# Modulation weights taken in k-slices of 2048 columns, and one low part made a step sooner

## The diff under test

The sixteen later modulation units are now two groups of eight. A group covers 2048 columns, a unit of it one k-slice of 128 rows by those 2048 columns. Its four blocks of 512 columns go to the four groups of 32 partitions of bank 6, and the eight units add up there. So a group is copied to SBUF once, at steps c = 4 and c = 8, and turned into columns by four products whose right side picks two columns of each 32 from the identity. Apart from this, VectorE makes the low part of the last differential tile (q = 4) in the same attention step as ScalarE's high part; that of the others stays one step behind.

```diff
         if s <= 16:
-            units.append(("ada", 4 + (s - 1) // 2, (s - 1) % 2))
+            units.append(("ada", (s - 1) // 8, (s - 1) % 8))
...
         def unit_src(i):
             kind, c, u = units[i]
+            if kind == "ada":
+                return w_ada[:, u, 2048 * (c + 1):2048 * (c + 2)], UNIT
...
                     if kind == "ada":
-                        sp.wait_ge(ada_mm, 2 * c + u + 1)
+                        sp.wait_ge(ada_mm, 8 + 8 * c + u + 1)
...
             def ada_later(s):
-                n = units.index(("ada", 4 + (s - 1) // 2, (s - 1) % 2))
+                b, k = (s - 1) // 8, (s - 1) % 8
+                n = units.index(("ada", b, k))
                 pe.wait_ge(raw_in[n % RAW_MIX], 16 * (n // RAW_MIX + 1))
-                ada_piece(4 + (s - 1) // 2, (s - 1) % 2, raw(n % RAW_MIX))
+                if k == 0:
+                    pe.wait_ge(mod_part, 4 + b)
+                for x in range(4):
+                    ins = pe.matmul(bank(6)[32 * x:32 * x + 32, 0:512], cs3[:, k, :], raw(n % RAW_MIX)[:, x, :], start=(k == 0), stop=(k == 7))
+                ins.then_inc(ada_mm, 1)
+
+            def ada_quarter_columns(b):
+
+                pe.wait_ge(ada_ev, 4 + b + 1)
+                picked = ident[:, :].rearrange("p (q r) -> p q r", r=32)[:, :, 0:2]
+                for j in range(4):
+                    ins = pe.matmul(bank(6)[:, 8 * j:8 * j + 8].rearrange("p (q s) -> p q s", s=2), arow[:, j * P:(j + 1) * P], picked, start=True, stop=True)
+                ins.then_inc(ada_col, 1)
...
-                        if u == 1 and i == 0:
-                            ada_columns(3 + c)
+                        if u == 1 and i == 0 and c % 4 == 0:
+                            ada_quarter_columns(c // 4 - 1)
...
+            def ada_quarter_evacuate(b):
+                ve.wait_ge(ada_mm, 8 + 8 * (b + 1))
+                ve.wait_ge(ada_col, 4 + b)
+                ve.tensor_copy(arow[:, :], bank(6)).then_inc(ada_ev, 1)
+
+            def ada_quarter_modulation(b):
+                ve.wait_ge(ada_col, 4 + b + 1)
+                c = 16 * (b + 1)
+                ve.tensor_tensor(mc[:, c:c + 16, :].rearrange("p (q j) s -> p q j s", j=4), bank(6)[:, 0:32].rearrange("p (j q s) -> p q j s", j=4, q=4),
+                                 vT[:, 16 + c:32 + c].rearrange("p (q j) -> p q j", j=4).unsqueeze(3).broadcast_to([P, 4, 4, 2]), ALU.add).then_inc(mod_part, 1)
...
-                if c:
-                    ada_evacuate(3 + c)
+                if c in (4, 8):
+                    ada_quarter_evacuate(c // 4 - 1)
...
-                if c:
-                    ada_modulation(3 + c)
+                if c in (4, 8):
+                    ada_quarter_modulation(c // 4 - 1)
...
-            ve.wait_ge(mod_part, 12)
+            ve.wait_ge(mod_part, 6)
...
-                for q in flush.get(i - 1, []):
-                    attention_lo(ve, q)
+                for q in flush.get(i - 1, []) + flush.get(i, []):
+                    if q == NT - 1 and q in flush.get(i, []) or q != NT - 1 and q in flush.get(i - 1, []):
+                        attention_lo(ve, q)
```

More of the change, by code:

```diff
@@ L405, in unit_src @@
             kind, c, u = units[i]
+            if kind == "ada":
+                return w_ada[:, u, 2048 * (c + 1):2048 * (c + 2)], UNIT
             w = 256 if (kind, c) == ("in", 4) else 512
             col = {"in": [QA, KA, VA, QB, KVB] + [GA + 512 * j for j in range(4)]}.get(kind, [512 * j for j in range(12)])[c]
-            m = {"ada": w_ada, "in": w_in, "pa": w_pa, "pb": w_pb, "out": w_out}[kind]
+            m = {"in": w_in, "pa": w_pa, "pb": w_pb, "out": w_out}[kind]
             return m[:, 4 * u:4 * u + 4, col:col + w], w
@@ L745, in load_unit @@
                 src, w = unit_src(n)
-                sp.dma_start(raw(n % RAW_MIX)[:, :, 0:w], src).then_inc(raw_in[n % RAW_MIX], 16)
+                slot = raw_mix[:, n % RAW_MIX * UNIT:(n % RAW_MIX + 1) * UNIT] if w == UNIT else raw(n % RAW_MIX)[:, :, 0:w]
+                sp.dma_start(slot, src).then_inc(raw_in[n % RAW_MIX], 16)
             load_unit(0)
@@ L1473, in ada_piece @@
                 if u == 0 and a >= 2:
-                    pe.wait_ge(mod_part, a - 1 if a < 4 else a)
+                    pe.wait_ge(mod_part, a - 1)
                 for x in range(4):
```

## The program it belongs to

```python
def adaln(cvec, w_ada, b_ada):                       # w_ada: (1024, 6 * 1024)
    m = (jax.nn.silu(cvec) @ w_ada + b_ada)[..., None, :]
    return jnp.split(m, 6, axis=-1)

# for each of the two token sets, with its own conditioning vector
sh1, sc1, g1, sh2, sc2, g2 = mod
h = rms_norm(x, p['g_pre_mix']) * (1 + sc1) + sh1
qa, ka, va, qb, kb, vb, ga, gb = split_projection(h, p['w_in'])
...
oa = diff_attention(...)      # 5 tiles of 128 queries x 4 heads
ob = ...                      # windowed attention, 5 tiles
x = x + g1 * rms_norm(merge_branches(oa, ob, ga, gb, p), p['g_post_mix'])
return channel_sublayer(x, sh2, sc2, g2, p)          # 32 experts, 2 per token
```

## Where the time went without the edit

| | before |
|---|---|
| median of 3 runs | 1110.23 us |
| the profiled execution's own time | 1109.77 us |
| its span in the profile | 1108.0 us |
| TensorE busy | 993.3 us (90%), 5551 products |
| VectorE busy | 356.0 us (32%) |
| ScalarE busy | 284.6 us (26%) |
| mean granted TensorE clock | 0.96 |
| transfers of `raw_mix<-in_w_ada` | 16 of 1024 KB, median 6.8 us from issue to landing |
| packets under 8 KB | 48050 of 73334 |

### Its profile

One profiled execution on the slowest core, in us unless ns is written; L12 is line 12 of the kernel. 1 busy time (PEld: TensorE's weight loads), 2 busy tenths in 40 slices (PEclk: granted clock), 3 DMA queues, 4 the chain that ended last, 5 costly groups with the idle time before them and its releaser, 6 DMA issues. The chain is left out here.

```text
span 1108.0 us, 14004 instructions
## 1 busy us (share of the span) xinstructions
PE 993.3 (90%) x5551; PEld 593.1 (54%) x5551; DVE 356.0 (32%) x640; ACT 284.6 (26%) x539; POOL 145.8 (13%) x234
## 2 busy tenths in 40 slices
PE   4899999999988889999995999997799998767976
PEld 2677778777766767888873333332233333222322
DVE  3554034121358888554185010000000000000007
ACT  4233214312357766212360100000000100000014
POOL 2123213000011220200031010000000110000002
PEclk9999999999969999999995999998899999888998
DMA  9733525444560022643376999999999999999994
GB/s 355 268 114 129 153 97 193 171 159 162 197 220 1 1 96 77 239 129 127 148 306 218 418 416 421 420 421 420 420 422 420 420 421 420 421 421 420 422 420 182
DMA packets 73334, 301.60 MB, mean 272 GB/s; under 512 B 8044, under 2 KB 14317, under 8 KB 48050
## 3 DMA queue, kind: packets, MB, share of 16 engines
q1 hardware_dynamic: 62064, 271.07, 61.8%
q0 software_dynamic: 11040, 29.54, 7.7%
q10 hardware_dynamic: 162, 0.05, 0.0%
HBM read 283.34 MB, written 25.33 MB: 279 GB/s over the span
## 5 line engine op out<-in xcount | busy, mean ns | idle before, releaser
L1459 PE MATMUL psum<-w_hi,act_hi 128*128 128x512 f32 (+1 forms) x480 | 187.4, 390 | 1.5 <-ACT rows L1235 1.4
L1461 PE MATMUL psum<-w_hi,act_lo 128*128 128x512 f32 (+1 forms) x480 | 183.0, 381 | 0.0
L1460 PE MATMUL psum<-w_lo,act_hi 128*128 128x512 f32 (+1 forms) x480 | 182.7, 381 | 0.0
L1869 PE MATMUL psum<-rows_ring,expert_x_columns 128*64 128x512 f32 (+1 forms) x488 | 119.0, 638 | 11.2 <-DMA rows_ring<-in_w_e 10.5
L1869 PE MATMUL psum<-weights_ring,expert_x_columns 128*64 128x512 f32 (+1 forms) x456 | 124.3, 616 | 5.2 <-DMA rows_ring<-in_w_e 4.8
L1390 ACT ACTIVATE expert_y<-psum 128x512 f32<-128x512 f32 x18 | 10.8, 598 | 420.1 <-PE psum L1880 420.1
L1459 PEld LDWEIGHTS psum<-w_hi,act_hi 128*128 128x128 f32 x480 | 90.2, 188 | 30.8 <-issue 14.2
L1461 PEld LDWEIGHTS psum<-w_hi,act_lo 128*128 128x128 f32 x480 | 90.2, 188 | 17.8
L2003 DVE TENSOR_TENSOR w_lo<-raw_mix,w_hi 128x2048 fp32r<-128x2048 f32 (+1 forms) x24 | 52.8, 2202 | 145.5 <-ACT w_hi L1130 145.5
L1460 PEld LDWEIGHTS psum<-w_lo,act_hi 128*128 128x128 f32 x480 | 90.4, 188 | 16.1
L1869 PE MATMUL psum<-raw_mix,expert_x_columns 128*64 128x512 f32 (+1 forms) x272 | 75.6, 618 | 3.8 <-DMA raw_mix<-in_w_e 1.3
(11 more groups left out here) (363 smaller groups left out, 1368.5 us busy)
## 6 DMA issues: line engine op xcount, KB each, us to landing
rows_ring<-in_w_e SPq DMA_DIRECT2D x71, 1024.0 KB, 27.5
weights_ring<-in_w_e SPq DMA_DIRECT2D x63, 1024.0 KB, 27.2
raw_mix<-in_w_e SPq DMA_DIRECT2D x36, 1024.0 KB, 26.8
raw_mix<-in_w_in SPq DMA_DIRECT2D x16, 1024.0 KB, 5.6
raw_mix<-in_w_ada SPq DMA_DIRECT2D x16, 1024.0 KB, 6.8
expert_slot_of_its_own<-in_w_e SPq DMA_DIRECT2D x11, 1024.0 KB, 28.7
pt<-in_w_e SPq DMA_DIRECT2D x11, 1024.0 KB, 27.0
ada_first<-in_w_ada SPq DMA_DIRECT2D x8, 1024.0 KB, 14.4
```

The source lines that it names most:

```text
L1459: pe.matmul(out, a_hi(ka_), w_hi[:, kw, :], start=s, stop=False)
L1460: pe.matmul(out, a_hi(ka_), w_lo[:, kw, :], start=False, stop=False)
L1461: ins = pe.matmul(out, a_lo(ka_), w_hi[:, kw, :], start=False, stop=e)
L1869: ins = pe.matmul(out[x * w:(x + 1) * w, :], expert_xT[:, a:a + w], ring(slots[x % len(slots)])[:, kk * 512:(kk + 1) * 512], start=(k == 0 ...
```

## On the chip

Change in run time: -0.77%.

The changed kernel takes 1101.85 us, the median of four runs (1100.38 to 1102.26); the kernel before took 1109.96 us in the same comparison (four runs, 1108.80 to 1111.46). The ratio is 0.9923, with a 95% interval of 0.9911 to 0.9934: 0.77% faster, 8.1 us. The profiled execution is the fastest of the four, 1100.38 us, with a span of 1098.6 us, so the two profiles differ by 9.4 us in span where the medians differ by 8.1 us.

What follows compares the result with a forecast made beforehand. The prediction took TensorE to bound the input projection and its progress to release everything behind attention; 4.9 us from folds plus 1.5 us from the low part made 6.4 us, from 1110.2 to 1103.8 us, between 1101.0 and 1107.5.

Steps and rivals of the forecast that it cites:

- TensorE is the limit in the projection, and only what is taken off it counts: Input projection: TensorE busy for all of 50 us, so relief of VectorE and the transfers is worth nothing.
- A fold costs 0.81 us, six of them 4.9 us: Input projection: six of eight later folds of the row parts go, each 0.81 us of TensorE's stream, 4.9 us together.
- The two folds that stay cost no more with eight columns: Input projection: the two remaining folds move eight columns instead of two, counted as nothing, and bring no new wait.
- The low part is made sooner, and TensorE's wait of 2.1 us mostly goes, for 1.5 us: Attention, before the norm products: they start 1.7 us sooner; with VectorE's copy and maximum later, 1.5 us of gain is left.
- Everything behind is released by TensorE's progress, so the sum passes through: Behind both gains, expert loads included: TensorE's progress releases everything, so the whole 6.4 us reaches the kernel's time.
- The way to a slower kernel, one more fall of the clock: Stretch bound by TensorE: another clock fall costs some 8 us, giving about 1112 us; slower by over 0.2% had chance 0.04.

## Afterwards

### Why the prediction was right, and which of its terms were small

The measured gain is 8.1 us, from 1109.96 to 1101.85 us (ratio 0.9923, interval 0.9911 to 0.9934). The prediction said 6.4 us and 1103.8 us, with a range of 1101.0 to 1107.5 that holds the measured time, near its fast end: the gain was put 1.7 us too low. The main cause is the six folds that TensorE no longer does among the projection's products. The stretch from the first later modulation product to the first score product went from 252.7 to 246.9 us. With six such folds put back on TensorE, and everything else of the change kept, it was 252.7 us again and the kernel took 1108.57 us, only 2.2 us below the kernel before (1110.79 us, the median of sixteen runs taken with this experiment and the others). The smaller part, 1.9 us, is the wait for the low part.

**TensorE is the limit in the projection, and only what is taken off it counts.** Right. VectorE lost six copies and six additions there and the weight transfers got rows of 8 KB instead of 2 KB, but with the folds back the stretch had its old length to the tenth of a microsecond. The median time from issue to landing of these transfers went from 6.8 to 6.9 us, so the longer rows gained nothing here, where the DMA engines were busy for 0.45 of the time.

**A fold costs 0.81 us, six of them 4.9 us.** The mechanism was right and the size too small: the stretch shortened by 5.82 us, 0.97 us for each fold, and with the k-slices alone, the low part left where it was, the kernel took 1104.91 us, 5.9 us less than before (interval 4.6 to 7.6). The prediction took 0.81 us, from the fold's start to the next product's start. But the product behind the fold was followed at 0.32 us instead of 0.23, and the next eight intervals were 0.2325 us on average, (127.33 - 125.47) / 8, where the undisturbed stream goes at 0.2266. That adds about 0.09 and 0.05 us: 0.95 us in all. The better measure would have been the time from a product well ahead of the fold to one well behind it.

The fold's own cost does not come from the columns that it moves: four products in full float32 show as eight weight loads and eight products, 0.101 us for each pair, and with eight moving columns in place of two the group took the same 0.81 us. That it is the weight loads that cost is argued from this; no run changed them alone. The Trainium skill, page "TensorE: Matmul & The Clock Gate", section "LDWEIGHTS (loading the stationary operand)", puts a load at its columns divided by 1.2 in nanoseconds, which is 107 ns for 128 columns and an estimate of 0.85 us for eight; this trace shows 0.81 us from the group's start to the next product.

**The two folds that stay cost no more with eight columns.** Right: 0.81 us to the next product, as with two.

**The low part is made sooner, and TensorE's wait of 2.1 us mostly goes, for 1.5 us.** Right, and slightly low. TensorE waited 0.35 us before the norm products, that stretch went from 17.5 to 15.6 us, and the next was 51.2 us in both kernels. The prediction had taken 0.2 us off for VectorE's copy and maximum coming later; nothing was lost to them. With this part alone the kernel took 1108.10 us, 2.7 us less than the kernel before in those sixteen runs (interval 1.6 to 3.9 us).

The prediction left out what the clock can do in this wait. In the profile of the k-slices alone, where TensorE still waited 2.1 us, the clock fell during the wait and stood at its lower level for about 3.4 us, and the stretch behind it took 52.7 us instead of 51.2. In the kernel before, the same wait left the clock at 1.00. So in some executions the shorter wait may be worth 1.5 us more than the 1.9 us of these two profiles; how often is not known, since each kernel was profiled once.

**Everything behind is released by TensorE's progress, so the sum passes through.** Right. The last product of the output projection came 9.4 us sooner and the span was 9.4 us shorter, and the experts' part kept its length (505.6 and 505.9 us). There the transfers set the pace, with the DMA engines of the kernel before busy for 0.63 of the time from 560 to 600 us and for all of it from 600 to 1000 us, and they too had started sooner: the first expert weights were issued at 493.75 us before and at 484.36 us after, 9.4 us sooner.

**The way to a slower kernel, one more fall of the clock.** It did not happen in the stretches bound by TensorE, where the granted clock was 1.00 in both kernels.

The two terms as the traces have them, 5.8 and 1.9 us, make 7.7 of the 8.1 us; the rest is well inside the interval of 7.3 to 9.9 us that the ratio gives. The two profiles differ by 9.4 us, which is 1.7 more than these terms. Of this, 1.0 us came before the first later modulation product and 0.7 us in the differential steps, and no part of the change is shown to bring either. The differential steps took 67.1 us with the low part alone, all folds in place, and 67.9 us with the low part and the folds put back, so they differ by as much without the removed folds; whether their absence has a part in it is open. At the start, the eight loads of the first modulation weights had been issued by 23.56 us in the profile before and by 22.29 us in the one after. The first transfer of the units that the change reshapes was then issued 1.0 us sooner too, first before, then after:

```profile
39.37 0.37 SPq L746 DMA_DIRECT2D raw_mix<-in_w_ada  x1
38.37 0.34 SPq L749 DMA_DIRECT2D raw_mix<-in_w_ada  x1
```

From this issue to the first later modulation product it was 18.5 us in all five profiles (18.49 to 18.54), with the longer rows and without. So the differences at the start, 56.9 to 57.9 us among the five, arose before any changed transfer was issued, and the longer rows have no share in them. With the rows kept and the folds back, the kernel was no faster than with the low part alone (1108.57 and 1108.10 us).

### What to carry to other kernels

Where TensorE is busy without a gap, count a small job put between its products by the distance between undisturbed products on both sides, not by the distance from its start to the next product: here 0.97 us against 0.81. Accumulating k-slices in PSUM, so that four partial rows are turned once for 2048 columns and not once for every 512, pays there even though the products themselves stay the same, since a product with two moving columns took as long here as one with eight, 0.1 us for each weight load and product. And when a wait names an engine that was itself only busy with something less urgent, look whether the awaited operation could already have run: moving it ahead of one copy and one maximum gave back 1.8 us of the stretch and cost nothing behind it.

### What the runs showed of the hardware

**A clock fall of varying length.** The fall of TensorE's clock where attention begins did not have the same length in runs of nearly the same work. Busy time and clock by stretch, first of the kernel before:

```profile
312.00:316.00 4.00, 1.48 (x9) 1.14 (x11) 1.23 (x6) 1.85 (x11) 0.89 (x2) 0.60 0.52 178
316.00:328.00 12.00, 12.00 (x62) 9.21 (x64) 9.83 (x18) 8.77 (x25) 0.39 (x2) 0.50 1.04 348
328.00:332.00 4.00, 3.78 (x30) 3.17 (x29) 3.69 (x13) 2.26 (x6) 1.32 (x3) 0.76 0.46 155
```

The changed kernel, 6.8 us sooner:

```profile
306.00:310.00 4.00, 2.24 (x14) 1.77 (x14) 1.84 (x8) 2.38 (x13) 0.63 (x2) 0.54 0.56 187
310.00:314.00 4.00, 4.00 (x20) 2.97 (x22) 2.11 (x5) 1.95 (x8) 0.39 (x2) 0.50 1.04 348
314.00:318.00 4.00, 4.00 (x28) 3.04 (x29) 3.93 (x7) 3.26 (x8) 0.00 (x0) 0.68 1.04 348
```

The clock fell while TensorE waited, in a stretch in which it was busy for 1.48 of 4 us (2.24 of 4 us in the second). It then stood at its lower level, 1.2 GHz, for about 17 us in the kernel before and about 10 us in the changed one, worked out from the mean clocks of these rows. With a mean clock of 0.87 the differential steps took 67.9 us, with 0.92 they took 67.1 to 67.2. It was 0.87 in the kernel before and in the one with the folds put back, and 0.92 with the whole change, with the k-slices alone and with the low part alone. So both were seen with and without the earlier low part, and both with the folds in place; without the folds only 0.92 was seen, in two profiles, which is too few to say whether they have a part in it. The two kernels with the folds and the earlier low part differ by 0.8 us there (67.9 and 67.1): a difference of this size between two single traces can be the clock's. The Trainium skill, page "TensorE: Matmul & The Clock Gate", section "What's actually happening", says of a kernel's start that the number of products run at the lower clock is "run-variable"; these traces show such a variation in the middle of a kernel, between 17 and 10 us.

**The same short wait, with and without a fall.** TensorE's wait of 2.1 us for the low part left the clock at 1.00 in the kernel before. With the k-slices alone, in a wait of the same length at the same place, the clock fell and stayed at its lower level for about 3.4 us, at a cost of 1.5 us in the stretch behind.
